# Output projection of tiles 0 and 1 begun with six mixer blocks, decay squares on GpSimd, unread matmuls in TensorE's waits, and a new order of issue

## The edit

1. The plan of each engine is new. Streams P and F on TensorE now yield after each of the first seven matmuls of a tile's first x projection and of a tile's first FFN unit, so that other work can stand between them.
2. The 94 unread matmuls of `pe_cond` are gone. A new stream Z (`pe_unread`) issues unread 128x256 matmuls wherever the plan says, into a bank that is free at that place; the new plan has about 420 of them, all in the first part of the kernel.
3. The output projection of tiles 0 and 1 begins once six blocks of `MS` are there: the first four (tile 0) or three (tile 1) of the eight output blocks are summed over blocks 0 to 5 in their own banks, and finished when all eight are there.
4. In rounds 0 and 1 the square of the decay is a tensor product on GpSimd (`pool_square`, 128x1024 f32, one per block), no longer ScalarE's; in round 2 it stays on ScalarE.
5. On VectorE the copies of the last states, the sum of the two scans and the product with `MS` of a pair of blocks come after the scans of both.

```diff
@@ -52,6 +52,9 @@
         (0, 0, (2, 3)), (0, 1, (2, 3)), (0, 2, (2, 3)),
         (1, 0, (0, 1)), (1, 1, (0, 1)), (1, 2, (0, 1)),
         (1, 0, (2, 3)), (1, 1, (2, 3)), (1, 2, (2,)), (1, 2, (3,))]
+
+OP_FIRST = (4, 3)
+OP_EARLY = (6, 6)
 HELD = (12, 13)
 
 CSETS = [(0, 0, 8), (0, 1, 8), (0, 2, 4), (0, 3, 4), (1, 0, 8), (1, 1, 8), (1, 2, 8)]
@@ -311,7 +314,7 @@
         for _ in range(n):
             next(streams[name])
     for name, s in streams.items():
-        assert next(s, None) is None, name
+        assert name == "Z" or next(s, None) is None, name
 
 
 def tsl(tt):
...
@@ -361,7 +363,7 @@
         "c_mm c_cp ct_mm c_op cond "
         "f_mm f_tanh f_op f_free "
         "n_sq p_st m_st n_ln n_rs n_tm n_h xh_ok h0a h0d "
-        "x_mm cv_mm yg_mm xr_ok xc_ok xcs_ok xcb_ok yg_ok ex_ok sq_ok sr_ok w_ok bx_ok mz_ok sc_ok stc_ok ad_ok ms_ok "
+        "x_mm cv_mm yg_mm xr_ok xc_ok xcs_ok xcb_ok yg_ok ex_ok sq_ok sqs_ok sr_ok w_ok bx_ok mz_ok sc_ok stc_ok ad_ok ms_ok "
         "o_mm ro_ok se_mm se_ok u_mm u_ok v_mm va_ok vg_ok bn_ok ve_ok vt_ok mx_mm mx_ok mc_ok mu_ok "
         "fin_ok l_mm l_sq l_st l_rs").split()
 LANDS = (RF + ["rg%d" % i for i in range(4)] + ["hs0", "hs1", "rm0", "rm1", "rm2", "rt1", "rt2", "rt3"]
@@ -518,6 +520,25 @@
             return slot[name], name, val
 
 
+        at = {"use": 0, "mixer": False, "open": set()}
+
+        def pe_unread(e):
+
+            while True:
+                if at["use"] >= 4:
+                    b = at["use"] % 4
+                    sem, val = FREES[at["use"] - 4]
+                    e.wait_ge(S[sem], val)
+                elif at["mixer"]:
+                    b = 3
+                    e.wait_ge(S["n_ln"], 1)
+                else:
+                    b = 6
+                    e.wait_ge(S["cond_in"], 2)
+                if b not in at["open"]:
+                    e.matmul(banks[b][:, 0:256], lhsT=onesB[:], rhs=condT[:].rearrange("p a b -> p (a b)"), start=True, stop=True)
+                yield
+
         def pe_cond(e):
 
             c = 0
@@ -538,10 +559,6 @@
                     mm.then_inc(S["c_mm"], 1)
                     c += 1
                     yield
-                    if f == 0:
-                        for _ in range((10, 12, 18, 18, 8, 8, 8, 12)[kc]):
-                            e.matmul(banks[6][:, 0:256], lhsT=onesB[:], rhs=condT[:].rearrange("p a b -> p (a b)"), start=True, stop=True)
-                        yield
                 e.wait_ge(S["c_cp"], f + 1)
                 for q in range(4):
                     mm = e.transpose(out=banks[7][:, q * 128:(q + 1) * 128], in_=tff[:, 0, q * 128:(q + 1) * 128], identity=identF[:])
@@ -588,6 +605,8 @@
                                 sem, val = h_done(k, kc)
                                 e.wait_ge(S[sem], val)
                             mm = e.matmul(banks[b], lhsT=wx[:, kc, :], rhs=h[:, kc, tsl(tt)], start=(kc == 0), stop=(kc == KC - 1))
+                            if c == 0 and kc < KC - 1:
+                                yield
                         mm.then_inc(S["x_mm"], 1)
                         freed.append(("xr_ok", n_x(r, c, i)))
                         yield
@@ -629,7 +648,7 @@
 
         def pe_mixer(e):
 
-            yg, freed = 0, []
+            at["mixer"] = True
             for r, tts in enumerate(ROUNDS):
                 bank = [4, 5, 6] if r == 0 else [5, 6]
 
@@ -783,22 +802,35 @@
         def pe_ffn(e):
 
             def take(use):
+                at["use"] = use + 1
                 if use >= 4:
                     sem, val = FREES[use - 4]
                     e.wait_ge(S[sem], val)
                 return use % 4
 
-            for u in UNITS:
+            for n, u in enumerate(UNITS):
                 if u.kind == "op":
-                    name, val, _ = SRING.at[("o", u.tt, u.m)]
-                    wv = w3(slot[name])
-                    e.wait_ge(S[name], val)
+                    def part(v, kcs):
+                        name, val, _ = SRING.at[("o", v.tt, v.m)]
+                        wv = w3(slot[name])
+                        if kcs[0] == 0:
+                            e.wait_ge(S[name], val)
+                            take(v.use)
+                        for kc in kcs:
+                            mm = e.matmul(banks[v.use % 4], lhsT=wv[:, kc, :], rhs=MS[:, kc, tsl(v.tt)], start=(kc == 0), stop=(kc == KC - 1))
+                        return mm
+
                     if u.m == 0:
+
+                        at["open"] = {v.use % 4 for v in UNITS[n:n + OP_FIRST[u.tt]]}
+                        e.wait_ge(S["ms_ok"], 8 * u.tt + OP_EARLY[u.tt])
+                        for v in UNITS[n:n + OP_FIRST[u.tt]]:
+                            part(v, range(OP_EARLY[u.tt]))
+                            yield
                         e.wait_ge(S["ms_ok"], 8 * (u.tt + 1))
-                    b = take(u.use)
-                    for kc in range(KC):
-                        mm = e.matmul(banks[b], lhsT=wv[:, kc, :], rhs=MS[:, kc, tsl(u.tt)], start=(kc == 0), stop=(kc == KC - 1))
+                    mm = part(u, range(OP_EARLY[u.tt], KC) if u.m < OP_FIRST[u.tt] else range(KC))
                     mm.then_inc(S["f_mm"], 1)
+                    at["open"].discard(u.use % 4)
                     yield
                 elif u.kind == "st":
                     take(u.use)
@@ -816,6 +848,8 @@
                                 e.wait_ge(S["n_h"], n_t(NK[(u.l, 1, u.tt)], kc))
                             mm = e.matmul(banks[b], lhsT=wv[:, kc, u.j % 2 * 128:(u.j % 2 + 1) * 128], rhs=h[:, kc, tsl(u.tt)],
                                           start=(kc == 0), stop=(kc == KC - 1))
+                            if u.first and i == 0 and kc < KC - 1:
+                                yield
                         mm.then_inc(S["f_mm"], 1)
                         yield
                 else:
@@ -983,16 +1017,19 @@
                             nsp = dcol[:, NSP4 + z * 8 + c:NSP4 + z * 8 + c + 1]
                             e.activation(out=s.t1[:, z, :], in_=s.t1[:, z, :], func=AF.Exp, bias=nsp, scale=nsp).then_inc(S["ex_ok"], 1)
                             yield
-                    for c in blocks:
+                    for c in blocks if w == 2 else ():
                         s = set_of(r, c)
-                        for z in ((0, 1) if w == 2 else (slice(0, 2),)):
-                            e.wait_ge(S["ex_ok"], n_z(r, c, z if w == 2 else 1))
-                            e.activation(out=s.t2[:, z, :], in_=s.t1[:, z, :], func=AF.Square).then_inc(S["sq_ok"], 1)
+                        for z in range(2):
+                            e.wait_ge(S["ex_ok"], n_z(r, c, z))
+                            e.activation(out=s.t2[:, z, :], in_=s.t1[:, z, :], func=AF.Square).then_inc(S["sqs_ok"], 1)
                             yield
                     for c in blocks:
                         s = set_of(r, c)
                         for z in ((0, 1) if w == 2 else (slice(0, 2),)):
-                            e.wait_ge(S["sq_ok"], n_zz(r, c, z if w == 2 else 1))
+                            if w == 2:
+                                e.wait_ge(S["sqs_ok"], 2 * c + z + 1)
+                            else:
+                                e.wait_ge(S["sq_ok"], n_c(r, c))
                             e.activation(out=s.t2[:, z, :], in_=s.t2[:, z, :], func=AF.Sqrt, bias=1.0, scale=-1.0).then_inc(S["sr_ok"], 1)
                             yield
             for hf in range(2):
@@ -1191,7 +1228,7 @@
                             e.scalar_tensor_tensor(out=s.t3[:, z, :], in0=s.t3[:, z, :], scalar=1.0, in1=xcv,
                                                    op0=ALU.add, op1=ALU.mult).then_inc(S["w_ok"], 1)
                             yield
-                    for c in range(p, p + step):
+                    def products(c):
                         s = set_of(r, c)
                         for z in zs:
                             nz = n_zz(r, c, z if w == 2 else 1)
@@ -1199,33 +1236,43 @@
                             e.wait_ge(S["w_ok"], nz)
                             e.tensor_tensor(out=s.t3[:, z, :], in0=s.t3[:, z, :], in1=s.t2[:, z, :], op=ALU.mult).then_inc(S["bx_ok"], 1)
                             yield
-                            if w == 1:
-                                for zz in range(2):
-                                    a4 = s.t1[:, zz, :].rearrange("p (s w) -> p s w", w=256)
-                                    e.memset(a4[:, :, 255 * zz], 0.0).then_inc(S["mz_ok"], 1)
-                            for zz in ((z,) if w == 2 else (0, 1)):
-                                if zz == 0 or w == 2:
-                                    e.wait_ge(S["bx_ok"], nz)
-                                if w == 1:
-                                    e.wait_ge(S["mz_ok"], n_z(r, c, zz))
-                                fl = slice(None, None, 1 - 2 * zz)
```

(81 more changed lines are left out.)

3 lines of the change are left out of this document (removed).

## The program it belongs to

```python
def rglru_mixer(h, h0, w_in, conv_w, conv_b, ga_w, ga_b, gx_w, gx_b, lam, w_out):
    x, y = jnp.split(h @ w_in, 2, axis=-1)
    y = jax.nn.gelu(y)
    x = conv_centred(x, conv_w, conv_b)             # depthwise, width 4
    # r, ig: block-diagonal 64x64 maps of x, for two directions z
    r = sigmoid(xh @ ga_w + ga_b); ig = sigmoid(xh @ gx_w + gx_b)
    log_a = -8.0 * r * softplus(-lam)
    a = jnp.exp(log_a)
    bx = jnp.sqrt(-jnp.expm1(2.0 * log_a)) * (ig * x)     # sqrt(1 - a*a)
    hf_last, hf = linear_scan(a[0], bx[0], h0[:, 0], reverse=False)
    hb_last, hb = linear_scan(a[1], bx[1], h0[:, 1], reverse=True)
    return ((hf + hb) * y) @ w_out, (hf_last, hb_last)

def layer(x, c, i):                                 # D = 1024, D_FF = 2816
    m = adaln(c, mod_w[i], mod_b[i])                # silu(c) @ mod_w + mod_b, six vectors
    h = rmsnorm(x, norm_mix[i]) * (1 + m[1]) + m[0]
    x = x + m[2] * mixer_i(h)
    h = rmsnorm(x, norm_ffn[i]) * (1 + m[4]) + m[3]
    return x + m[5] * ((silu(h @ w_gate) * (h @ w_up)) @ w_down)
```

## The kernel as it stood

| | us |
|---|---|
| median of 3 runs (lowest to highest) | 1571.37 (1565.75 to 1698.74) |
| the profiled execution, own time | 1566.88 |
| its span on the slowest core | 1565.3 (cores 1543.7 to 1565.3) |
| TensorE busy | 1426.7 (91%) |
| VectorE, ScalarE, GpSimd busy | 892.7, 650.4, 194.1 |
| mean granted clock, all cores | 0.964 to 0.968 |

### Profiler output for the unedited kernel

One profiled execution on the slowest core, in us unless ns is written; L12 is line 12 of the kernel. 1 busy time (PEld: TensorE's weight loads), 2 busy tenths in 40 slices (PEclk: granted clock), 3 DMA queues, 4 the chain that ended last, 5 costly groups with the idle time before them and its releaser, 6 DMA issues.

```text
span 1565.3 us, 20589 instructions; the slowest of 8 cores (1543.7 to 1565.3 us)
## 1 busy us (share of the span) xinstructions
PE 1426.7 (91%) x6714; PEld 641.2 (41%) x6714; DVE 892.7 (57%) x1304; ACT 650.4 (42%) x865; POOL 194.1 (12%) x353
## 2 busy tenths in 40 slices
PE   4855987669999989989999999999999999999997
PEld 2412332223444434434444444444444444444444
DVE  1577578352778853653268736451678446643446
ACT  2586776462888831662122107172121036301023
POOL 4111011012121021001101110101000000100000
PEclk9876998899999999999999999999999999999999
DMA  9996078459543568445454373545233434974402
GB/s 174 168 191 98 10 142 171 73 91 154 92 88 55 87 157 129 78 81 102 78 104 82 54 138 59 83 72 88 48 54 68 68 54 75 211 126 88 75 1 108
DMA packets 50185, 151.58 MB, mean 97 GB/s; under 512 B 5410, under 2 KB 11042, under 8 KB 49572
## 3 DMA queue, kind: packets, MB, share of 16 engines
q0 software_dynamic: 45312, 133.32, 50.7%
q1 hardware_dynamic: 4772, 16.96, 3.4%
HBM read 270.94 MB, written 8.42 MB: 178 GB/s over the span
## 4 chain that ended last, share of the span: by engine, by line
PE 77%; DMA 13%; issue 4%; ACT 3%; DVE 2%; another core or an unknown queue 1%; POOL 1%; DVEq 0%; ACTq 0%; POOLq 0%
PE pb L817 34%; PE pb L830 18%; PE pb L699 4%; PE pb L769 3%; PE pb L749 3%; DMA ringF<-ffn_u 3%; PE pb L590 3%; PE pb L652 3%; DMA ringF<-modw 3%; DMA ringM<-lru_w_out 2%; PE pb L557 2%; DMA ringF<-ffn_g 2%; PE pb L800 2%; PE pb L666 1%; PE pb L607 1%
## 5 line engine op out<-in xcount | busy, mean ns | idle before, releaser
L817 PE MATMUL pb<-h,ringF 128*128 128x512 bf16 x2624 | 598.1, 384 | 33.3 <-DMA ringF<-ffn_u 22.7
L817 PEld LDWEIGHTS pb<-h,ringF 128*128 128x128 bf16 x2624 | 256.7, 99 | 350.6 <-issue 56.9
L830 PE MATMUL pb<-FS,ringF 128*128 128x512 bf16 x1312 | 295.5, 381 | 8.3 <-DVE FS L1335 6.4
L938 ACT ACTIVATE tff<-pb 128x512 f32<-128x512 f32 x176 | 104.4, 595 | 385.7 <-PE pb L817 379.2
L1342 DVE SCALAR_TENSOR_TENSOR x_fm<-pb,modT,x_fm 128x512 f32<-128x512 f32 x200 | 149.4, 749 | 153.2 <-PE pb L830 135.5
L1331 DVE SCALAR_TENSOR_TENSOR tff<-tff,pb 128x512 f32<-128x512 f32 x176 | 120.6, 685 | 161.1 <-ACT tff L938 160.6
L830 PEld LDWEIGHTS pb<-FS,ringF 128*128 128x128 bf16 x1312 | 128.1, 98 | 163.2 <-issue 12.8
L1335 DVE TENSOR_TENSOR FS<-tff,pb 128x512 bf16<-128x512 f32 x176 | 120.5, 685 | 100.1 <-PE pb L817 96.6
L889 ACT ACTIVATE h<-x_fm 128x1024 bf16<-128x1024 f32 x76 | 76.3, 1047 | 174.4 <-DVE x_fm L1238 107.0
L1103 DVE SCALAR_TENSOR_TENSOR tmpn<-x_fm,amod,rstd 128x512 f32<-128x512 f32 x120 | 86.5, 747 | 32.8 <-ACT rstd L901 29.7
L915 ACT ACTIVATE h<-tmpn,modT 128x512 bf16<-128x512 f32 x120 | 83.3, 718 | 41.4 <-DVE tmpn L1103 41.1
(11 more groups left out here) (203 smaller groups left out, 1460.0 us busy)
## 6 DMA issues: line engine op xcount, KB each, us to landing
ringF<-ffn_g POOLq DMA_DIRECT2D x45, 512.0 KB, 7.0
ringF<-ffn_u POOLq DMA_DIRECT2D x45, 512.0 KB, 6.8
ringF<-ffn_d POOLq DMA_DIRECT2D x36, 512.0 KB, 7.6
ringF<-modw POOLq DMA_DIRECT2D x34, 512.0 KB, 9.8
x_fm<-xin SPq DMA_DIRECT2D x4, 2048.0 KB, 14.2
yout<-x_fm SPq DMA_DIRECT2D x12, 512.0 KB, 5.1
ringM<-lru_in POOLq DMA_DIRECT2D x20, 256.0 KB, 6.5
ringM<-lru_w_out POOLq DMA_DIRECT2D x19, 256.0 KB, 8.9
```

The lines of the kernel that those rows point to most:

```text
L817: mm = e.matmul(banks[b], lhsT=wv[:, kc, u.j % 2 * 128:(u.j % 2 + 1) * 128], rhs=h[:, kc, tsl(u.tt)], start=(kc == 0), stop=(kc == KC - 1))
L830: mm = e.matmul(banks[b], lhsT=wv[:, jj, u.m % 2 * 128:(u.m % 2 + 1) * 128], rhs=FS[:, jj, tsl(u.tt % 2)], start=(jj == 0), stop=(jj == u. ...
L938: e.activation(out=tff[:, 1 + u.n % 3, :], in_=banks[u.use % 4], func=AF.Tanh, scale=0.5).then_inc(S["f_tanh"], 1)
```

## On the chip

Change in run time: -1.2%.

| | before | changed |
|---|---|---|
| median, us (lowest to highest) | 1570.94 (1565.75 to 1698.74) | 1549.79 (1548.88 to 1552.52) |
| ratio to before, 95% interval | | 0.9879 [0.9851, 0.9907] |
| a second occasion, beside three variants | 1562.15 | 1547.28, ratio 0.9901 [0.9888, 0.9914] |
| average of all eight cores, second occasion | 1551.9 | 1538.1 |
| spans of the cores in the profiled execution | 1543.7 to 1565.3 | 1533.4 to 1548.4 |

The change makes the kernel 15 to 19 us faster (1562.15 x 0.0099 and 1570.94 x 0.0121). Ratios and core averages leave out executions in which the cores of one die ran at a lower granted clock; the medians hold all of them.

What follows compares the result with a forecast made beforehand. TensorE was taken to bound the kernel, with the gain in the first 400 us. Terms 12 + 4 + 6 + 3 - 4, about 21 us off 1566, gave a forecast of 1546 us, range 1527 to 1567.

Steps and rivals of the forecast that it cites:

- What bounds the kernel: Whole kernel: TensorE bounds it, 1426.7 of 1565.3 us busy; what the change can take lies in the first 400 us.
- Clock, 12 us, less 4 for spill: First 400 us: unread matmuls in gaps remove slow-clock time, 12 us kept of about 28; overrunning short gaps costs 4.
- a faster TensorE would only wait longer for weights: FFN units after 318 us, where gaps end with a weight load: a reason to keep only 12 us of clock gain.
- Early projection, 4 us: Gaps before the last mixer blocks (4.13 and 1.67 us): 24 and 18 output-projection matmuls move in, saving 4 us.
- Squares on GpSimd, 6 us: Mixer rounds 0 and 1: squares of about 2.1 us hide on GpSimd, saving 6 us in round 0, less in 1.
- The strongest rival, 1580 us: GpSimd's in-order queue holds squares back, delaying weight loads; TensorE waits for VectorE in layer 1: 1580 us, no separate chance.
- Order, 3 us: Order of issue: gates go ahead of condition matmuls that wait for loads, saving 3 us.

Runs made afterwards that it cites:

- the new order alone: Changed kernel without its unread matmuls after the first 100, without early projection, and with squares back on ScalarE: 1557.40 us, ratio to before 0.9931.

## Looking back

### Why the prediction was right, with one term of the wrong sign and two of the wrong size

1546 us was forecast with a range of 1527 to 1567, and 1549.8 was measured. The main cause of the gain is that TensorE loses less time in the first 400 us, and three parts of the change bring it about, each of about the same size: the new order of issue, early projection and the unread matmuls. With unread matmuls after the first 100, early projection and GpSimd squares all taken out of the changed kernel it still ran 10.8 us faster than before (1557.40 us, ratio 0.9931, interval 0.9897 to 0.9964); beside the kernel before of another occasion (1562.15 us) it is 4.8 us, so the order is worth 5 to 11 of 15 to 19 us. Early projection adds about 8 us, the unread matmuls about 6, and the squares on GpSimd take about 2 away; the three together are worth 10.1 us (1557.40 against 1547.28). The kernels were timed on several occasions, between which the kernel before moved from 1562 to 1571 us, so the parts need not add up to the 15 to 19 us exactly.

- **What bounds the kernel.** Forecast: TensorE, with all that can be won in the first 400 us. Mostly so: TensorE's lag behind its own full-clock work (elapsed time less useful columns at 2.4 GHz, median of the cores) fell by 17.4 us by 1500 us, and by 13.8 us of that at 400 us. Another 4 us come later; with the new order alone the lead on the kernel before grows from 4.8 us at 400 us to 7.9 at 1500, so they fit the order.
- **Clock, 12 us, less 4 for spill.** The term credits the unread matmuls with a faster clock and takes off what of them runs beyond a gap. The net of 8 us was near: taking out the 311 later unread matmuls cost 5.8 us by the medians (1553.11 against 1547.28, side by side) and 7.2 by the ratios. Both halves were too small by themselves. The slow clock cost 16.3 us less at 400 us with them, and the spill was 10 us: 40.5 us of unread matmuls stood in place of 30.1 us of gaps. The step that a faster TensorE would only wait longer for weights was wrong. Between useful matmuls the wait for FFN weights after 300 us was 2.40 us with them and 2.62 without (medians of the cores), and the weights came at 310 instead of 314 us. That ring slots come free sooner is a likely reason; no run isolated it. The Trainium skill (TensorE: Matmul & The Clock Gate, Part 1) says that the throttled state is the default and that activity releases it. The trace agrees: the same 16 matmuls took 3.61 us after unread matmuls had filled most of the gap and 6.37 us after a gap left open.
- **Early projection, 4 us.** Right in kind, about half in size: without it the kernel took 1554.91 us, 7.6 more than the changed kernel's 1547.28 on another occasion (by the ratios to the kernel before 1 to 5 more). The term counted only the gaps in front of the projection as the kernel before has them, 4.13 and 1.67 us. The new order moves and lengthens these gaps: with the order alone TensorE waits 1.0 us for tile 0's last blocks and 11.3 us for tile 1's (medians of the cores; 4.0 and 1.1 before). At tile 1 that is room for all 18 early matmuls, and the 42 of both tiles are 9.1 us at 216 ns each (an estimate from the full-clock spacing of the traces), nearer to the 7.6 than the gaps of the kernel before are. In the kernel without early projection TensorE waited 7.26 us behind 37 unread matmuls and then had all 64 matmuls to do, the first 8 at half clock (3.57 us); with it the tile's projection ended 4 to 6 us sooner.
- **Squares on GpSimd, 6 us.** The wrong sign. With the squares back on ScalarE the kernel took 1544.80 us, 2.5 less than the changed kernel on another occasion (by the ratios 6 to 9 less). The forecast had the length about right (2.1 us; the median was 1.91) and took the square for hidden, with ScalarE's time saved. Neither held. With the squares on GpSimd and nothing queued between them, ScalarE's last square root of tile 0 ended at 119.5 us; with the squares on ScalarE it ended at 119.6, so nothing was saved there; in the changed kernel it ended at 126.6. And VectorE slows down meanwhile: its product into `MS` took 2.20 us under a square instead of 0.69, and VectorE was busy 905.7 us in the changed kernel and 896.1 with the squares back on ScalarE, with the same instructions. The last block of tile 0 was ready at 135.6 us in the changed kernel, at 134.6 with nothing queued between the squares, and at 131.5 with the squares on ScalarE: what is lost is mostly lost on VectorE.
- **The strongest rival, 1580 us.** Squares held back in GpSimd's queue were seen (ScalarE waited 5.00 us for one) but were not the cost: with the squares moved ahead of the loads the kernel took 1546.60 us against 1547.28. TensorE's waits for VectorE in layer 1's mixer did not grow (2.1 us between 400 and 600 us, 2.7 before).
- **Order, 3 us.** The term was mis-sized, at 5 to 11 us instead of 3 (10.8 by its own ratio, interval 5.6 to 16.2), and its reason too narrow: the forecast priced gates going ahead of condition matmuls only. The order makes the last block of tile 0 ready 10.6 us sooner (131.4 against 142.0 us). With the new order up to 296 us and the old one after it, 4.1 us were left of the gain; the rest is made later, mostly between 400 and 800 us. Which exchange of steps does that was not isolated: from 250 to 400 us the new order waits 7 us less for FFN weights but 5 us more for the normed h. Putting back the order of the very first projections changed nothing (0.9905 against 0.9901 of before).
- **The sum.** It came out within 4 us because errors cancelled, which is luck: order and early projection were set 5 to 11 us too low, the squares 8 us too high, and the clock net 1 to 2 us too high. The terms add up to 21 us, and 21 off 1566 is 1545, not 1546; the kernel before took 1570.94 us beside the changed one, so the forecast also began 5 us lower than the measurement did.

### What to carry to other kernels

A lead on the bounding engine counts only past the next thing that it must wait for: with the new order alone 12 us were ahead at 260 us and 1 us at 320, as 11.3 us went into one wait. So price a change behind the next common wait, not in front of it, and price together the parts that make a wait and the parts that fill it: here the order opened a gap of 11.3 us that early projection could use. Unread matmuls that keep the clock up are paid in full wherever the gap turns out shorter than their number; here four were run for every three that fitted a gap. Before work moves to GpSimd, look at what VectorE does at that moment, and count the stretch of its instructions as part of the price.
